# A chunk's key rows by transposing DMA in place of TensorE turns and a ScalarE copy

## The edit

`kt` of a chunk is written by eight DMA transfers that transpose on the way: transfer j reads 128 channels by 128 tokens of `xc_d` (rows of 256 bytes) and writes 128 tokens by 128 channels of `kt`. They are issued on SyncE's queue, chunks 0 and 1 ahead of the third stage's weights, every later chunk one chunk ahead, each behind a wait for the last state update of the chunk that used the buffer before. The eight turns, the copy and the place of `kt` in the rotation of the banks are gone. The state update waits for the transfers and for ScalarE's second `vt` copy.

```diff
+    d_kt = sigs("d_kt", 2)
@@ the list RING
         if pl_[0] == "in":
-            RING += [("v", pl_[1], pl_[2], 0), ("v", pl_[1], pl_[2], 1), ("kt", pl_[1], pl_[2])]
+            RING += [("v", pl_[1], pl_[2], 0), ("v", pl_[1], pl_[2], 1)]
@@ ring_free
-        if u[0] in ("v", "kt", "q", "ogt"):
+        if u[0] in ("v", "q", "ogt"):
@@ sync_prog
+        def load_kt(c):
+            if c >= 2:
+                sp.wait_ge(*p_st.of((c - 2) // 4, (c - 2) % 4, 3, 1))
+            for j in range(8):
+                sp.dma_start(out=kt[c % 2][:, j * 128:(j + 1) * 128], in_=xc_d[j][:, c * P:(c + 1) * P], transpose=True).then_inc(*d_kt[c % 2].inc(c))
+
@@
+        load_kt(0)
+        load_kt(1)
         for it in range(NBLK + 1):
             b = it - 1
             for t in range(4):
+                if 2 <= 4 * it + t + 1 < 4 * NBLK:
+                    load_kt(4 * it + t + 1)
                 if it == 0:
                     for name in ((), ("pa",), ("gm0",), ("pm0",))[t]:
                         load_w(0, name)
@@ tensor_prog, place "in"
-                ring_wait("kt", a, t)
-                for j in range(8):
-                    ins = pe.transpose(bank16(ring("kt", a, t))[:, j * 128:(j + 1) * 128], xcc[a % 2][:, j, t * P:(t + 1) * P], ident_b[:])
-                ins.then_inc(*p_c.inc("kt", a, t))
@@ tensor_prog, place "st"
                 pe.wait_ge(*v_vt.of(a, t))
-                pe.wait_ge(*a_c.of("kt", a, t))
+                pe.wait_ge(*a_c.of("v", a, t, 1))
+                pe.wait_ge(*d_kt[tb].of(4 * a + t))
@@ scalar_prog, place "in"
-                ac.wait_ge(*p_c.of("kt", a, t))
-                ac.copy(kt[t % 2][:], bank16(ring("kt", a, t))).then_inc(*a_c.inc("kt", a, t))
```

## The computation

```python
D_MODEL, BATCH, SEQ = 1024, 8, 4096
M_HEADS, M_HEAD_DIM, M_CHUNK = 4, 256, 128

xc = jax.nn.silu(_causal_conv(x_m, conv_w, conv_b))          # (B, S, 1024)
qm = jnp.einsum('bshd,hde->bshe', xch, w_qm)
km = jnp.einsum('bshd,hde->bshe', xch, w_km) * (M_HEAD_DIM ** -0.5)
vm = jnp.einsum('bshd,hde->bshe', x_m.reshape(B, S, 4, 256), w_vm)
...
# _mlstm_chunkwise, per head and chunk of 128 tokens
c_loc = jnp.einsum('bhcs,bhcsd,bhcse->bhcde', e_src, v, k)   # sum over the chunk's tokens
c_st = decay * c_st + gain * c_l                             # carried from chunk to chunk
num_inter = jnp.einsum('bhde,bhte->bhtd', c_st, q_c)
smat = jnp.einsum('bhcte,bhcse->bhcts', q, k) * jnp.exp(dmat - m_t[..., None])
num = w_inter[..., None] * num_inter + jnp.einsum('bhcts,bhcsd->bhctd', smat, v)
```

## Where the time went without the edit

| | |
|---|---|
| device time, three runs | 2157.88 us median (2148.7, 2157.88, 2316.42) |
| profiled execution | 2137.99 us, span 2136.2 us on its slowest core |
| cores | 2112.5 to 2136.2 us, granted TensorE clock 0.895 to 0.898 |
| busy over the span | PE 81%, DVE 61%, ACT 47%, POOL 44%, PEld 42% |
| chain that ended last | PE 38%, POOL 15%, DMA 13%, issue 12%, DVE 11%, ACT 7% |
| DMA | 262311 packets, 347.28 MB, mean 163 GB/s |
| `kt` copy by ScalarE | 32 times, 1012 to 1040 ns, the first at 1201.6 us |

### Its profile

How to read it: one execution, slowest core, us unless ns; L and a number is a source line. 1 busy time by engine, 2 the same in 40 slices (tenths; PEclk the granted TensorE clock), 3 DMA queues, 4 the chain that set the end, 5 groups by cost and what they waited for, 6 DMA issues and landing times.

```text
span 2136.2 us, 29094 instructions; the slowest of 8 cores (2112.5 to 2136.2 us)
## 1 busy us (share of the span) xinstructions
PE 1732.5 (81%) x9528; PEld 889.0 (42%) x9695; DVE 1302.7 (61%) x3098; ACT 1013.0 (47%) x2152; POOL 947.3 (44%) x991
## 2 busy tenths in 40 slices
PE   5479599788699999999999768777777777687775
PEld 2134264343355555555555434333433333333332
DVE  2557667765466766766656655656656565747554
ACT  1132212223477878877777554444434353534321
POOL 1256455675111211213313158392928283745643
PEclk9889879998899999999999768888898989888888
DMA  9765532657765465464445455556463637362733
GB/s 241 156 221 172 185 118 89 161 145 168 153 164 151 152 174 152 154 166 137 147 123 157 156 153 159 184 169 206 142 224 124 232 119 257 92 235 91 234 119 118
DMA packets 262311, 347.28 MB, mean 163 GB/s; under 512 B 71568, under 2 KB 225296, under 8 KB 250896
## 3 DMA queue, kind: packets, MB, share of 16 engines
q1 hardware_dynamic: 161888, 244.91, 35.9%
q10 hardware_dynamic: 79984, 80.05, 12.1%
q0 software_dynamic: 20288, 20.45, 6.7%
HBM read 258.43 MB, written 108.40 MB: 172 GB/s over the span
## 4 chain that ended last, share of the span: by engine, by line
PE 38%; POOL 15%; DMA 13%; issue 12%; DVE 11%; ACT 7%; SPq 2%; ACTq 2%; POOLq 0%; DVEq 0%
PE ps L65 36%; POOL qr L83 6%; DMA o_d<-orow 5%; DMA y<-xr 3%; POOL m L83 3%; SPq L113 2%; DMA WA<-w_in 2%; DVE bn L104 2%; PE ps L68 2%; ACT e L71 2%; ACTq L113 1%; DVE Cst L89 1%; POOL yminT L83 1%; DMA wada<-w_ada 1%; POOL xr L83 1%
## 5 line engine op out<-in xcount | busy, mean ns | idle before, releaser
L65 PE MATMUL ps<-hB,W 128*128 128x512 bf16 x1480 | 362.7, 384 | 9.0 <-issue 6.0
L83 POOL TENSOR_TENSOR qr<-rt,rt 128x512 bf16<-128x512 f32 x128 | 242.9, 1930 | 195.6 <-DVE rt L83 189.1
L65 PE MATMUL ps<-hT,WA 128*128 128x512 bf16 x998 | 239.2, 395 | 35.3 <-DVE rt L83 19.4
L71 ACT ACTIVATE Pb<-sm,orow 128x256 bf16<-128x256 f32 (+1 forms) x384 | 181.5, 473 | 104.0 <-DVE orow L92 103.7
L65 PEld LDWEIGHTS ps<-hB,W 128*128 128x128 bf16 x1536 | 144.5, 99 | 152.6 <-issue 17.9
L86 POOL TENSOR_SCALAR ob<-tnh 128x512 bf16<-128x512 f32 x128 | 100.7, 787 | 232.9 <-ACT tnh L71 216.9
L65 PE MATMUL ps<-W,hB 128*128 128x512 bf16 x744 | 179.3, 380 | 1.4 <-issue 0.2
L65 PEld LDWEIGHTS ps<-hT,WA 128*128 128x128 bf16 x1024 | 102.0, 101 | 161.3 <-issue 25.8
L89 DVE SCALAR_TENSOR_TENSOR cacc<-xm,convw,cacc 128x512 f32<-128x512 bf16 x192 | 159.8, 833 | 6.8
L92 DVE CUSTOM_DVE_ANT_0 sm<-ps,masks 128x256 f32<-128x256 f32 (+1 forms) x384 | 128.3, 390 | 55.2 <-DMA o_d<-orow 40.2
L89 DVE SCALAR_TENSOR_TENSOR Cst<-Cst,gx,ps 128x257 f32<-128x257 f32 x256 | 111.1, 475 | 83.0 <-ACT Cb L71 48.2
(11 more groups left out here) (176 smaller groups left out, 3505.4 us busy)
## 6 DMA issues: line engine op xcount, KB each, us to landing
wr<-wbf_d SPq DMA_DIRECT2D x56, 1024.0 KB, 7.6
xt<-x SPq DMA_DIRECT2D x32, 512.0 KB, 7.3
xr<-x ACTq DMA_DIRECT2D x32, 512.0 KB, 8.0
y<-xr SPq DMA_DIRECT2D x32, 512.0 KB, 8.7
o_d<-orow SPq DMA_DIRECT2D x96, 132.0 KB, 3.3
q_d<-qr SPq DMA_DIRECT2D x96, 128.0 KB, 1.8
orr<-o_d ACTq DMA_DIRECT2D x21, 528.0 KB, 12.2
W<-w_in POOLq DMA_DIRECT2D x9, 1024.0 KB, 28.2
```

What stands on the lines that cost most here:

```text
L65: return self.real.matmul(*a, **k) if self.real is not None else Nothing()
L71: return self.real.activation(*a, **k) if self.real is not None else Nothing()
L83: return self.real.tensor_tensor(*a) if self.real is not None else Nothing()
```

## Timing with the edit

Change in run time: +0.63%.

The changed kernel took 2156.79 us (median of 20 runs) where the kernel before took 2146.73 us (median of 20 runs): a ratio of 1.0063, with a 95% interval of 1.0035 to 1.0090. It is a little slower, by some 8 to 19 us, where 2135 us and a gain of 18 us had been forecast. The time lies inside the forecast range of 2105 to 2225 us, but it moved the other way.

A forecast was written before the change was run, and what follows sets the result against it. It took a chunk-by-chunk chain between TensorE and ScalarE or VectorE, with no engine full, to bound the third stage. 2153 minus 25 plus 5 gave about 2135 us, 8 times in 10 between 2105 and 2225.

The forecast's parts named there:

- The pacing of the stage: Third stage: no engine full; a chunk-by-chunk chain from TensorE to ScalarE or VectorE and back sets the pace.
- The removal: Third stage: dropping eight TensorE turns and one ScalarE copy per chunk saves about 25 us of 53 us.
- its start of 2153 us: Whole kernel: time before the change, taken between the two close earlier runs, 2153 us.
- The transfers: Third stage: 256 transfers of 32 KB fit SyncE's queue; a chunk's keys take 3 to 8 us, asked 26 us ahead.
- The late start: Start of third stage, once: first keys queue behind 3 MB of other loads and come 3 to 6 us late.
- The way to a slower kernel that the prediction named: Third stage: serial 3 us transposing transfers, 24 us per chunk, delay weights, stores, loads: 2230 us; over 2% slower 0.24.

## Looking back

### Why the prediction was wrong

**The main cause.** The work that was taken away was hardly on the path. With the eight TensorE turns and the ScalarE copy of every chunk gone and no transfers in their place from the third chunk on, the third stage took 940.7 us, as against 940.9 us in the kernel before, of which some 5 us are a late start that this kernel still had. So the removal was worth about 5 us. Even that hangs on the new order in which the users meet the three PSUM banks: with the old order kept, the time between the first and the last state update was 811.1 us, as against 808.8 in the kernel before and 803.4 with the new one; the new order itself costs nothing. What was put in place of the removed work costs as much or more: a start of the recurrence 5 us later, and some 5 us for the transfers (the kernel before with the same transfers into unused memory: 946.4 us). In the traces this adds up to the 5 us by which the third stage grew, 940.9 to 945.8 us; by the scatter of the cores of one execution (940 to 955 us in the changed kernel) I estimate that each of these terms is uncertain by 2 to 4 us. The timed runs show 8 to 19 us more in all; what lies beyond 5 us was found in no stage of the one profiled execution and stays open.

**The pacing of the stage, which the prediction described in general words and did not read interval by interval.** It counted most of TensorE's saved time and a third of ScalarE's as a shorter chain, with TensorE busy 77.7 us in 100. The four chunk intervals of a block (512 tokens; each interval runs from one chunk's score mask to the next) say otherwise. Core 3, one block of the kernel before, one interval per row (us, then PE, PEld, DVE, ACT, POOL busy with counts, granted clock, DMA share, GB/s):

```profile
1448.96:1470.95 21.99, 14.28 (x91) 7.27 (x89) 17.92 (x53) 6.08 (x12) 5.43 (x10) 0.91 0.49 159
1470.95:1497.97 27.02, 20.05 (x110) 10.52 (x111) 18.91 (x41) 14.95 (x26) 23.30 (x20) 0.69 0.08 22
1497.97:1523.41 25.44, 21.91 (x114) 10.82 (x112) 15.81 (x38) 11.70 (x20) 24.16 (x22) 0.87 0.77 264
1523.41:1560.26 36.85, 30.60 (x155) 14.46 (x153) 16.48 (x41) 16.38 (x31) 12.95 (x14) 0.91 0.77 249
```

and one of the changed kernel:

```profile
1457.34:1479.47 22.13, 14.21 (x83) 7.01 (x81) 18.02 (x53) 4.45 (x10) 5.45 (x10) 0.92 0.55 176
1479.47:1507.07 27.60, 18.89 (x102) 9.87 (x103) 18.89 (x41) 14.46 (x25) 22.57 (x20) 0.70 0.19 25
1507.07:1533.78 26.71, 20.17 (x105) 10.22 (x103) 15.65 (x38) 12.09 (x22) 25.77 (x23) 0.94 0.89 266
1533.78:1570.76 36.98, 30.88 (x147) 14.31 (x146) 16.48 (x40) 13.75 (x27) 12.10 (x14) 0.91 0.97 266
```

In the first interval VectorE is busy 17.9 of 22 us and TensorE only 14.3. Around the start of the second, from 1466.6 to 1479.2 us, stands a chain through three engines; in the chain of waits of the kernel before it runs like this (start, us, what), once for each of eight column tiles, in two buffers:

```profile
1469.46 0.73 ACT e L71
...
1470.28 0.76 DVE e L89
...
1471.11 1.17 POOL yminT L83
```

The rest of the second interval is shared among ScalarE, TensorE and VectorE in turn. In the third GpSimd is busy 24.2 of 25.4 us; without its additions of ln_b, however, 5.5 us in each of these two intervals, the third fell only from 25.5 to 23.9 us and the second from 27.2 to 27.0, so other work is close behind. Only in the fourth is TensorE the busiest (30.6 of 36.9), and there it waits for ScalarE, which waits for a store of y to land before it may load x again:

```profile
1523.17 7.66 DMA y<-xr
...
1530.85 0.34 ACTq L113
...
1532.54 0.61 ACT e L71
...
1533.19 6.83 PE ps L65 x20
```

That these waits bind in the fourth interval is shown: with the stores of y issued ahead of the weight loads and GpSimd's ln_b additions left out, a store of y landed after 3.1 us instead of 8.4 (median), the fourth interval fell from 37.0 to 30.7 us and the whole kernel to 0.9706 of its time (0.9673 to 0.9740). For the first two intervals it is read from one block and was not tested. By mean over the cores, the change moved the four intervals from 23.5, 27.2, 25.5, 37.0 to 22.4, 27.0, 25.7, 37.7 us. Without the steady transfers they were 22.3, 26.6, 25.6, 37.7 us. So the removal saved 1.1 us in the first interval and gave 0.7 us back in the fourth even with no transfers there; what the transfers cost in this pair, some 0.6 us per block, does not lie in the fourth interval.

**The removal, put at 25 us of the 53 us of engine time taken away.** This is the step that failed, a mis-sized term. Measured were about 5 us: with the steady transfers left out as well, the third stage took 940.7 us with the late start in it, against 940.9. With the old order of the banks it was about nothing. The reason given, that TensorE's turns lay mostly on the path, was wrong with it. The other terms of the forecast matter less: the sum of 2153 minus 25 plus 5 is 2133, not 2135, its start of 2153 us was 6 us above the median of 20 runs of the kernel before, and the stage is 941 us long, not 850.

**The transfers, put at nothing in the steady part.** This step failed too: they cost some 5 us, 946.4 us of third stage with the transfers added to the kernel before, 940.9 without. SyncE had room for the issues, as predicted (its waiting fell from 856 to 513 us). A chunk's eight transfers took 15.3 us from the first issue to the last landing (median), not the 3 to 8 us forecast, but they were asked for early enough: after the start of the stage no state update of core 3 was found waiting for its key rows. The prediction did not count what the transfers do to the other queue. ScalarE's DMA issues took 96.5 us in the kernel before and 111.6 us with the transfers added to it. A second pair of kernels shows what that can cost: the kernel before and the changed one, both with the stores of y issued ahead of the weight loads and without the additions of ln_b. There ScalarE's issues took 108.3 and 140.4 us. ScalarE's next computation waits until they are done. In the fourth interval of a block, where half of a block's 32 transfers are issued, they went from 9.2 to 15.2 us and the interval from 30.7 to 34.4 us; with the steady transfers left out of this changed kernel they were 12.2 us and the interval 31.7. In the first pair they went from 8.4 to 10.6 us, but the fourth interval was 37.7 us with the steady transfers and without them. So that ScalarE's issues are how the transfers cost time is well supported for this second pair, and is not shown for the change itself. The Trainium skill, DMA: Bandwidth & Descriptors, section Issuing engines are not separate DMA queues, says that transfers started from different engines run on the same 16 DMA engines and interleave. The trace fits: xmc, a load of 256 KB on ScalarE's queue, landed after 4.4 us instead of 3.2 with the transfers on SyncE's. The same section calls the issuing time usually small beside the transfer; here three issues of orr took up to 7.69 us, beside 13.1 us (median on that core) from an issue to its landing.

**The late start, put at 3 to 6 us.** This was right in size: the first state update came 15.9 us after the first query product instead of 11.0, and 10.5 us with the keys of the first two chunks loaded before the second stage ends. The reason was half right. Loads issued before did hold back the first transfers: on core 3 the first, issued at 1180.47 us, landed after 8.2 us. But it is SyncE's own issuing that ended last: seven issues of 1.2 us or more stand ahead of the eighth transfer, which then landed 2.33 us after 1189.57 us (chain of waits, changed kernel, core 3):

```profile
1179.67 0.76 SPq L113
1180.47 1.37 SPq L113
...
1188.32 1.20 SPq L113
1189.57 2.33 DMA kt<-xc_d
```

Shorter issues alone would not have mended it. With plain transfers, whose issues take 0.44 us, in the kernel that also had the other waits taken away, the first state update still came 13.8 us after the first query product; there the queueing ended last, and the eighth transfer took 7.0 us to land on core 3.

**The way to a slower kernel that the prediction named**, serial transfers of 3 us that hold back weights and stores, did not come true: eight transfers overlap and land 6.7 us (median) after their issue, and the weight loads land after 8.0 us instead of 7.6. Delaying ScalarE's loads, named there as one effect among others, is the part that did occur (xmc after 4.4 us instead of 3.2).

### What to carry to other kernels

Before counting saved engine time as saved time, cut a period of the steady part into its intervals and name what ends last in each; an average share of 78% for TensorE hid that in three of four intervals another engine was busier. Ask of work moved to DMA what it does to the other queues: here transfers on SyncE's queue made ScalarE's issues 15 us longer in all. A load issued in the middle of a compute engine's program takes that engine's time; count its issue time, not only its landing. Eight small transfers in a row are also a latency for whoever waits for the last.

### What the runs showed of the hardware

A transposing transfer of 32 KB occupies SyncE for 1.23 us (median), a plain one of the same size for 0.44 us, and the median landing, on the core read, was 6.7 us for plain ones (in the kernel with the stores of y issued ahead of the weight loads and no additions of ln_b) and 6.7 to 7.6 us for transposing ones. In that kernel ScalarE's issues were as long beside plain transfers (141.2 us in all) as beside transposing ones (140.4 us). Even without transfers in the steady part it had 124.0 us of issues, against 108.3 us with the turns and the copy in place; that ScalarE comes to its issues earlier and meets earlier transfers still under way is a guess that no run tested.
